# Joining the attention stage of a decoder layer with the mLSTM stages in one block of engine programs

### What is the reference?

```python
def decoder_layer(h, p_l, w, mlstm0, conv0, past_kv):
    ...
    xn = rmsnorm(h, g_mix)
    proj = xn @ w_in
    ...
    i_pre = (mi + b_if[:M_HEADS]).astype(f32)
    log_f = jax.nn.log_sigmoid((mf + b_if[M_HEADS:]).astype(f32))
    hm, C, n, m = mlstm_chunkwise(mq..., mk..., mv..., i_pre, log_f, C0, n0, m0)
    ym = jax.nn.sigmoid(mo) * hm.reshape(B, T, M_WIDTH).astype(h.dtype)
    xc = cc * cx
    full = jnp.concatenate([conv0.astype(xc.dtype), xc], axis=1)
    conv = sum(conv_w[j] * full[:, j:j + T] for j in range(CONV_K))
    yc = cb * conv
    ...
    ys = stick_breaking(q, keys, vals, b_sb, ...)      # prompt: no past; decode: paged keys
    ...
    branches = jnp.stack([ym, yc, ys], axis=2)
    pb = jnp.einsum('btnw,nwd->btnd', branches, w_branch)
    g = jax.nn.sigmoid(gates.reshape(B, T, N_BRANCH, D_MODEL))
    h = h + jnp.einsum('btnd,de->bte', g * pb, w_out)
    ...
```

### Which lines change?

The five programs of `stick_breaking_prompt` are no longer run in a block of their own: they become plain functions that are returned and called ahead of the mLSTM stages in the last block. ScalarE no longer waits for its stores to land; SyncE and VectorE do, inside `project_mlstm`, before they first write to homes that the attention stage still uses. The gate weights `w_if` and `w_if2` are allocated after the other small tiles. SyncE issues the load of `w_if` and that of the next block's raw weights ahead of that wait, and the page table behind it. GpSimd clears the attention's semaphores at the start of `mlstm_prompt`. The diff is shown without the lines in which only the indentation changes.

```diff
@@ stick_breaking_prompt
-        with nc.Block() as block:
-            @block.sync
-            def _(sp):
+        def sync(sp):
...
             sp.wait_ge(s["tails_ready"], 1)
             sp.dma_start(io["conv_prompt"][0, 0, :, :], tail_rows[0:2, :]).then_inc(s["tails_out"], 16)
             sp.dma_start(io["conv_sample"][0, :, 1, :], tail_rows[2:2 + B, :]).then_inc(s["tails_out"], 16)
             sp.wait_ge(s["tails_out"], 32)
-            @block.tensor
-            def _(pe):
+        def tensor(pe):
...
-            @block.scalar
-            def _(act):
+        def scalar(act):
...
             send_conv(H - 1)
             send_y(2 * H - 1)
-                for i in range(2):
-                    act.wait_ge(y_sent[i], 16 * H)
-                act.wait_ge(s["conv_sent"], 16 * H)
-                act.wait_ge(s["gate_sent"], 16 * H)
+            act.wait_ge(s["tails_ready"], 1)
-            @block.vector
-            def _(dve):
+        def vector(dve):
...
-            @block.gpsimd
-            def _(pool):
+        def gpsimd(pool):
...
     k.blocks = base + H * NB
+    k.attention = s
+    k.attention_sent = (s["conv_sent"], s["gate_sent"], *y_sent)
+    return dict(sync=sync, gpsimd=gpsimd, tensor=tensor, scalar=scalar, vector=vector)
@@ project_mlstm
-        w_if = k.sb(ctx, "w_if", [P, KD, 2 * H])
-        w_if2 = k.sb(ctx, "w_if2", [P, KD, 2, 2 * H], F32R)
         raw = k.sb(ctx, "if_raw", [P, TB + 1, 2 * H])
...
         m_prev = k.sb(ctx, "m_prev", [P, TB + 1, H])
+        w_if = k.sb(ctx, "w_if", [P, KD, 2 * H])
+        w_if2 = k.sb(ctx, "w_if2", [P, KD, 2, 2 * H], F32R)
...
+        def wait_attention(eng):
+            for sent in k.attention_sent:
+                eng.wait_ge(sent, 16 * H)
+
         def sync(sp):
-            sp.dma_start(table[:, :], io["page_table"].rearrange("b g -> (b g)").unsqueeze(0)).then_inc(s["table_in"], 16)
             sp.dma_start(w_if[:, :, :], w_in[:, :, C_IF:C_IF + 2 * H],
                          allow_slow_non_contiguous=True).then_inc(s["w_in"], 16)
+            load_weights(k, sp, base + 1, 1, w_in[:, :, C_MQ + P:C_MQ + 2 * P])
+            wait_attention(sp)
+            sp.dma_start(table[:, :], io["page_table"].rearrange("b g -> (b g)").unsqueeze(0)).then_inc(s["table_in"], 16)
             sp.wait_ge(s["table_in"], 16)
...
-            with sp.Fori(0, B - 1) as q:
+            pages(0, 0)
+            load(base + 2, 0, 2)
+            pages(0, 1)
+            with sp.Fori(1, B - 1) as q:
                 load(base + q * 2 + 1, 1, q * 2 + 1)
                 pages(q, 0)
                 load(base + q * 2 + 2, 0, q * 2 + 2)
@@ project_mlstm, vector
             nc.vector.tensor_tensor(w_if2[:, :, 1, :], w_if[:, :, :], w_if2[:, :, 0, :].bitcast(F32),
                                     ALU.subtract).then_inc(s["w_ready"], 1)
+            wait_attention(dve)
+            dve.wait_ge(k.attention["tails_out"], 32)
@@ mlstm_prompt
         def gpsimd(pool):
+            pool.wait_ge(k.prob_ready, 1)
+            k.clear_semaphores(pool, k.attention_sems)
             split_ahead(k, pool, base, TB * NB)
...
     k.blocks = base + TB * NB
+    k.release(k.attention_sems)
@@ hybrid_layer
-            stick_breaking_prompt(k, s_T, v_tok, w_in[:, :, C_MQ:C_MQ + P])
-        k.old_sems = list(k.phase_sems)
+            k.old_sems = list(k.phase_sems)
+            attention = stick_breaking_prompt(k, s_T, v_tok, w_in[:, :, C_MQ:C_MQ + P])
+            k.attention_sems = k.phase_sems[len(k.old_sems):]
...
         with nc.Block() as block:
             @block.sync
             def _(sp):
+                attention["sync"](sp)
                 first["sync"](sp)
                 second["sync"](sp)
                 third["sync"](sp)
```

More of the change, by code:

```diff
@@ L498, in stick_breaking_prompt @@
         y_sent = [k.sem(ctx, f"sb_y_sent{i}") for i in range(2)]
-        with nc.Block() as block:
-            @block.sync
-            def _(sp):
[L502 to L509, removed]
-            @block.tensor
-            def _(pe):
[L513 to L553, removed]
-            @block.scalar
-            def _(act):
[L557 to L613, removed]
-                for i in range(2):
-                    act.wait_ge(y_sent[i], 16 * H)
-                act.wait_ge(s["conv_sent"], 16 * H)
-                act.wait_ge(s["gate_sent"], 16 * H)
-            @block.vector
-            def _(dve):
[L621 to L636, removed]
-                        masked, start = behind[:, 512 - n * P:512], 1.0
-                    else:
-                        masked, start = behind[:, 0:1].to_broadcast([P, 512]), left[:, hi:hi + 1]
-                    nc.vector.tensor_tensor_scan(left[:, lo:hi][:, ::-1], keep[:, u % 2, 0:n * P][:, ::-1], masked[:, ::-1],
-                                                 start, ALU.mult, ALU.max).then_inc(s["left_ready"], 1)
-                    if FIRST[u]:
-                        dve.wait_ge(s["beta_masked"], NFIRST[u] + 1)
-                    else:
-                        dve.wait_ge(s["beta_ready"], u + 1)
-                    dve.wait_ge(s["left_ready"], u + 1)
-                    nc.vector.tensor_tensor(prob[:, u % 2, 0:n * P], prob[:, u % 2, 0:n * P], left[:, lo + 1:hi + 1],
-                                            ALU.mult).then_inc(s["prob_ready"], 1)
[L650 to L653, removed]
-                    nc.vector.tensor_copy(y_out[:, e % 2, :], y[:, :]).then_inc(s["y_read"], 1)
-                def convolve(j, tap):
-                    weight = k.conv_w[:, tap, j:j + 1]
-                    if tap == 2:
-                        dve.wait_ge(s["cx_ready"], j + 1)
-                        nc.vector.tensor_scalar(conv, cx[:, 2:2 + TT], weight, None, ALU.mult)
-                        nc.vector.tensor_copy(tails[:, j, :], cx[:, T:T + 2 + B])
-                    else:
-                        nc.vector.scalar_tensor_tensor(out=conv[:, 0:T], in0=cx[:, tap:tap + T], scalar=weight,
-                                                       in1=conv[:, 0:T], op0=ALU.mult, op1=ALU.add)
-                        nc.vector.scalar_tensor_tensor(out=conv[:, T:TT], in0=k.conv_state[:, j, tap::2],
-                                                       scalar=weight, in1=conv[:, T:TT], op0=ALU.mult, op1=ALU.add)
-                    dve.drain()
-                leave(0)
-                for slot in range(H * SLOTS):
-                    j, e = divmod(slot, SLOTS)
-                    if slot + 1 < NU:
-                        leave(slot + 1)
-                    if slot - 1 in HALF_END:
-                        read_y(HALF_END.index(slot - 1))
-                    if e == 6:
-                        dve.wait_ge(k.acc_free, (base + j * NB + 2) * NCH + NCH)
-                        nc.vector.tensor_tensor(cx[:, 2:2 + TT], proj[:, 0, :], proj[:, 1, :], ALU.mult).then_inc(s["cx_ready"], 1)
-                    if 7 <= e <= 9:
-                        convolve(j, 9 - e)
-                        if e == 9:
-                            dve.sem_inc(s["cx_read"], 1)
-                    if e == 10:
-                        dve.wait_ge(k.acc_free, (base + j * NB + 3) * NCH + NCH)
-                        nc.vector.tensor_tensor(conv, conv, proj[:, 2, :], ALU.mult).then_inc(s["conv_ready"], 1)
-                read_y(2 * H - 1)
-                dve.wait_ge(s["tails_turned"], 1)
-                nc.vector.tensor_copy(tail_rows[:, :], z[0:2 + B, 0, :]).then_inc(s["tails_ready"], 1)
-            @block.gpsimd
-            def _(pool):
-                def mask_beta(u):
-                    h, i, kb, n = UNITS[u]
-                    pool.wait_ge(s["beta_ready"], u + 1)
-                    nc.gpsimd.affine_select(out=prob[:, u % 2, (n - 1) * P:n * P], in_=prob[:, u % 2, (n - 1) * P:n * P],
-                                            compare_op=ALU.is_gt, fill=0.0, base=0, pattern=[[-1, P]],
-                                            channel_multiplier=1).then_inc(s["beta_masked"], 1)
-                mask_beta(0)
-                for slot in range(H * SLOTS):
-                    n, c = divmod(slot, NCH)
-                    if c == 0:
-                        split_weights(k, pool, base + n + 1, (n + 1) % 2, (base + n + 1) // 2)
-                    if slot + 1 < NU and FIRST[slot + 1]:
-                        mask_beta(slot + 1)
@@ new lines, in sync @@
+        def sync(sp):
+            for n in range(1, H * NB):
+                j, b = divmod(n, NB)
+                load_weights(k, sp, base + n, n % 2, w_in[:, :, cols[b] + j * P:cols[b] + (j + 1) * P])
+            load_weights(k, sp, base + H * NB, 0, then)
+            sp.wait_ge(s["tails_ready"], 1)
+            sp.dma_start(io["conv_prompt"][0, 0, :, :], tail_rows[0:2, :]).then_inc(s["tails_out"], 16)
+            sp.dma_start(io["conv_sample"][0, :, 1, :], tail_rows[2:2 + B, :]).then_inc(s["tails_out"], 16)
+            sp.wait_ge(s["tails_out"], 32)
@@ new lines, in tensor, with scores, turn, values @@
```

(176 more changed lines are left out.)

### Where does the old version spend its time?

The page is one execution under the profiler, slowest core; times in us unless marked ns, Lnnn a source line. Parts: engine busy times, 40 slices in busy tenths (PEclk is TensorE's granted clock), DMA queues, the critical chain, the costliest instruction groups (busy, mean ns, idle before and its releaser), DMA issues. The chain is left out here.

```text
span 2071.3 us, 34579 instructions
## 1 busy us (share of the span) xinstructions
PE 2030.5 (98%) x12933; PEld 1982.7 (96%) x12933; DVE 877.9 (42%) x1444; ACT 435.7 (21%) x842; POOL 659.0 (32%) x427
## 2 busy tenths in 40 slices
PE   7999999999999999999999999999999999999998
PEld 6999999989998999999999999999999999999997
DVE  4110544444457666553566443213312321345556
ACT  4111333321111222222232132002101200221312
POOL 5322232222222222223455232323323232332434
PEclk8999999999999999999999999999999999999999
DMA  7231122114443454577655111111111111111313
GB/s 196 73 94 49 37 63 70 57 57 139 122 122 102 133 172 142 148 117 230 190 147 178 47 42 51 48 44 51 41 51 41 51 48 43 51 41 51 102 49 126
DMA packets 248697, 187.18 MB, mean 90 GB/s; under 512 B 18836, under 2 KB 221664, under 8 KB 248226
## 3 DMA queue, kind: packets, MB, share of 16 engines
q1 hardware_dynamic: 239490, 168.04, 29.0%
q10 hardware_dynamic: 9120, 17.93, 2.7%
HBM read 152.90 MB, written 33.06 MB: 90 GB/s over the span
## 5 line engine op out<-in xcount | busy, mean ns | idle before, releaser
L142 PE MATMUL acc<-x_hi,w_hi 128*128 128x344 f32 x2496 | 813.3, 326 | 6.8 <-PEq L499 3.5
L142 PE MATMUL acc<-x_hi,w_lo 128*128 128x344 f32 x2496 | 800.0, 321 | 0.0
L142 PE MATMUL acc<-x_lo,w_hi 128*128 128x344 f32 x2496 | 799.7, 320 | 0.0
L112 POOL TENSOR_SCALAR w_hi<-w_raw 128x1024 fp32r<-128x1024 f32 (+1 forms) x176 | 181.4, 1030 | 1197.8 <-PE acc L142 1039.7
L142 PEld LDWEIGHTS acc<-x_hi,w_hi 128*128 128x128 f32 x2496 | 471.9, 189 | 14.8 <-issue 9.6
L142 PEld LDWEIGHTS acc<-x_lo,w_hi 128*128 128x128 f32 x2496 | 471.6, 189 | 1.9 <-issue 1.9
L142 PEld LDWEIGHTS acc<-x_hi,w_lo 128*128 128x128 f32 x2496 | 471.4, 189 | 0.0
L115 POOL TENSOR_TENSOR w_lo<-w_raw,w_hi 128x1024 fp32r<-128x1024 f32 (+1 forms) x176 | 409.4, 2326 | 14.7
L142 PE MATMUL acc<-z_hi,w_hi 128*128 128x344 f32 x768 | 245.9, 320 | 0.0
L142 PE MATMUL acc<-z_hi,w_lo 128*128 128x344 f32 x768 | 245.3, 319 | 0.0
L142 PE MATMUL acc<-z_lo,w_hi 128*128 128x344 f32 x768 | 245.1, 319 | 0.0
(11 more groups left out here) (296 smaller groups left out, 2106.1 us busy)
## 6 DMA issues: line engine op xcount, KB each, us to landing
w_raw<-in_w_in SPq DMA_DIRECT2D x64, 512.0 KB, 4.4
page<-in_cache_k SPq DMA_DIRECT2D x64, 256.0 KB, 2.8
page<-in_cache_v SPq DMA_DIRECT2D x64, 256.0 KB, 2.7
w_raw<-in_w_up SPq DMA_DIRECT2D x32, 512.0 KB, 4.0
w_raw<-in_w_down SPq DMA_DIRECT2D x32, 512.0 KB, 4.1
merge_gate<-merge_gates SPq DMA_DIRECT2D x22, 516.0 KB, 3.9
merge_gates<-gate_out ACTq DMA_DIRECT2D x18, 516.0 KB, 4.0
w_raw<-in_w_ple_gate SPq DMA_DIRECT2D x16, 512.0 KB, 4.1
```

The lines of the kernel that those rows point to most:

```text
L112: nc.gpsimd.tensor_scalar(k.w_hi[:, par, 0:kb, :], k.w_raw[:, par, 0:kb, :], 1.0, 1.0, ALU.mult, ALU.mult).then_inc(k.w_rounded, 1)
L142: mm = k.nc.tensor.matmul(k.acc[:, c, 0:CW], w[:, par, i, :], x[:, i, cols], start=(i == 0 and j == 0), stop=(i == kb - 1 and j == 2))
```

### How long did it take before?

| | before |
|---|---|
| time, median of 3 (lowest to highest) | 2064.96 us (2063.34 to 2065.56) |
| profiled execution: time, span | 2073.09 us, 2071.3 us |
| PE busy | 2030.5 us (98%) |
| DVE busy | 877.9 us (42%) |
| POOL busy | 659.0 us (32%) |
| ACT busy | 435.7 us (21%) |
| granted TensorE clock, mean | 0.992 of full speed |
| projection matmuls (x_hi by w_hi), mean of one | 326 ns |

### What happened to the run time?

Run time stayed within half a per cent, down by 0.17%.

The changed kernel took 2063.12 us (median of 20 executions, 2060.34 to 2066.77), the kernel before 2066.26 us beside it. The ratio is 0.9983, with a 95% interval of 0.9976 to 0.9990: 3.5 us less, between 2 and 5. In a later set of runs it took 2063.92 us against 2065.99, a ratio of 0.9989 (0.9980 to 0.9999). It is faster, by less than 0.2%.

The account below looks back on a forecast made before the run. TensorE, busy for 98% of the span, was taken to bound the kernel. The terms -3.5 (stop), -2.8 (half clock) and +0.5 (wait for `q_own`) summed to -5.8 us; forecast 2059.3 us, range 2056.8 to 2063.0.

Parts of the forecast that it names:

- TensorE sets the end, so its stop is worth its full length: Joint between attention and mLSTM programs: TensorE's gap of 3.47 us lies on the path and goes, -3.5 us.
- Another 2.8 us for the half clock behind the stop: First projection chunk behind the joint: 6.57 us at half clock against 3.77 for the second, so 2.8 us more saved.
- Some 0.5 us lost to a wait for `q_own`: After two projection chunks, at about 462.7 us, TensorE waits for `q_own`, estimated ready at 463.2: 0.5 us given back.
- The split of the next block's weights: Behind the joint: split ending at 467.87 gets about 1 us earlier, TensorE arrives at about 467.9, so nearly even.
- Clearing the semaphores later costs nothing on the path: Start of `mlstm_prompt`: clearing the attention's semaphores falls on GpSimd, idle two thirds of the span; no term in the sum.
- A fall of over 0.2%: Whole kernel: the outcome faster by over 0.2%, chance 0.71.
- a case given 0.24: Whole kernel: the outcome of a time within 0.2% of the time before, chance 0.24.

### Why was the prediction right in its direction and too large in its size?

**The main cause.** The kernel is faster because TensorE no longer stops at the joint between the attention and the mLSTM stages. In a clean pair of executions, one of each kernel, that both kept the full clock there, the way from the transposes of the tails to the end of the first projection chunk was 8.12 us before and 4.40 us after, 3.72 us less, and the spans differed by 3.8 us. With one wait for the attention's stores put back on TensorE, and all else as changed, the kernel took 2067.03 us, the time of the kernel before (ratio 1.0000, 0.9991 to 1.0010), where the change alone stood at 0.9983 (up to 0.9990) and 0.9989 (up to 0.9999). The stop was then 3.10 us, as against 3.46 and 3.47 with the meeting of all engines: most of it is the landing of the stores.

**TensorE sets the end, so its stop is worth its full length: right.** All other engines are busy for under half of the time, and in that clean pair the spans moved by 3.8 us as TensorE's joint did by 3.72. The stop was priced at 3.47 us; the distance that went is 3.72, as the first matmul now also overlaps the last transposes (it starts 0.35 us after them, where they are recorded as 0.60 us long).

**Another 2.8 us for the half clock behind the stop, counted as lost each time: this is the step that failed.** TensorE's granted clock had been 0.50 of full speed behind the stop, and the price of it was read from that one execution. The sum allowed 6.3 us for stop and clock; the medians moved by 3.1 us on one set of runs and 2.1 on another. A second execution of the same kernel before showed the same stop, 3.46 us, and a granted clock of 1.00 behind it; with the wait for the stores put back alone, the clock over the first chunk averaged 0.70 and 1.55 us were lost; the execution that the prediction was read from lost 6.57 - 4.05 = 2.52 us, since even at full clock the first chunk takes 4.05 us and not the 3.77 of the second. The mean of the three is 1.4 us, half of the term, and the timed runs leave less than that (more on that at the end of this part). The term is real in kind: with 15 stops in the attention stage, each of the eleven of 3.3 to 5.2 us was followed by a slow stretch and none of the four of 1.74 us, and filling the stops with matmuls gave 12.4 us back (19.6 with the filling's own cost counted), though one rest of 1.73 us that the filling left was followed by a slow stretch too.

The Trainium skill, in TensorE: Matmul & The Clock Gate, section "What's actually happening", says that TensorE's clock is gated to half depending on how busy the engine has been, and that the count of slow matmuls at the start of a kernel varies from run to run. These traces show half clock and loss varying in the same way behind a stop in the middle of a kernel: 2.52, 1.55 and 0 us lost behind stops of 3.47, 3.10 and 3.46 us.

**Some 0.5 us lost to a wait for `q_own`, an operand that is made once the gate weights have come: it didn't come.** `q_own` was ready 0.89 us ahead of its matmul. The load of the gate weights was issued at 456.35 us, 3.6 us behind the start of the transposes where it had been 4.0, and VectorE could use it 2.26 us later, where it had taken 3.92. In the kernel before, VectorE's first use of the weights, issued at 458.61, was this:

```profile
462.53 0.20 DVE L923 CAST w_if<-w_if 128x64 fp32r<-128x64 f32 x1 [6.45 <-DMA w_if<-in_w_in]
```

The first gain was foreseen, the second not, and it isn't the new order of the loads: in the new order, with the wait for the stores put back on TensorE, it took 4.17 us (issued at 456.40, used at 460.57), and in the old order, with TensorE kept busy 2.9 us longer, 2.34 (458.66 and 461.00). What shortens it stays open. Without this term the forecast would have been a fall of 6.3 us, so leaving it out makes the miss larger, not smaller.

The split of the next block's weights was called nearly even with TensorE's arrival. It ended at 464.69, 1.06 us ahead of that block's first matmul at 465.75. The forecast's own figures said as much: a split 1 us earlier than 467.87, and TensorE there at 467.9.

**Clearing the semaphores later costs nothing on the path: right.** GpSimd sat idle 3.1 us longer ahead of one split for it, 11.83 us instead of 8.74, and TensorE never waited for that split.

**The predicted time.** 2059.3 us was forecast, 5.7 below the time before (the terms add up to 5.8, which gives 2059.2); the ratios put the change at 2061.4 to 2062.7 us on the same base. That lies inside the range of 2056.8 to 2063.0; the median itself, 2063.12, measured beside a base that came out 1.3 us higher, is 0.1 us above its upper end. A fall of over 0.2% was given 0.71; it was 0.17% and 0.11%, a case given 0.24. That the time lies in the range at all is due to the range's width. With the clock's term at 1.4 us the forecast would have been 3.7 + 1.4 = 5.1 us, still more than either interval holds (up to 5.0 and 4.1 us), while the stop alone, 3.7, lies inside both.

**What stays open.** The share of the clock in the timed gain is not resolved. Three traces at the joint say 1.4 us on average, which by an estimate lowers the mean granted clock by 0.0007 (2.8 us at half clock in 2065). But over whole executions the clocks hardly differ: 0.9951 over 53 executions of the kernel before and 0.9950 over 31 of the changed one, each mean with a standard error of 0.0002. Either the half clock is rarer at the joint than in three traces, or it turns up elsewhere when it stays away there. Both kernels have places for that. A stop of 3.1 us for split weights, some 530 us behind the joint, was followed by a slow stretch in four of six traces. The windows of 4 us behind it differ between the two executions of the kernel before (the granted clock is the last number but two):

```profile
992.15:996.15 4.00, 4.00 (x17) 4.00 (x18) 2.05 (x2) 1.36 (x2) 3.92 (x3) 0.64 0.11 43
```

```profile
986.57:990.57 4.00, 4.00 (x25) 4.00 (x26) 2.05 (x2) 1.43 (x2) 3.92 (x3) 1.00 0.06 24
```

And some 110 us behind the joint, 18 matmuls with operands of 16x8, 2.07 us in all and without a stop, were followed by a granted clock of 0.57 in two of the six traces and 1.00 in four. Telling the two apart needs more traces of the same two kernels.

### What carries over to other kernels?

Where one engine sets the time, a meeting of all engines, with the landing of the stores that it waits for, costs that engine its full length, here 3.7 us of 2065, even when that engine has no use for the stores; let the engine with the long work run on, and put the waits on the engines that reuse the buffers. Price a slow clock behind a stop from several executions, or multiply the stop until it shows in the time, before it goes into a sum in full. And compare two profiles stretch by stretch around the place of the change, not by their spans: here the spans differed by 9.9 us and the medians by 3.

### What did the runs show of the hardware?

- The clock behind a stop is a matter of the execution: a stop of 3.46 or 3.47 us in the same code was followed by a first chunk of 4.05 us in one execution and 6.57 in another. A stop of 3.1 us at a second place was followed by a granted clock of 0.58 to 0.67 over 4 us in four traces and of 1.00 in two.
- The length of the stop doesn't settle it. In one trace, stops of 1.74 us left the granted clock at 1.00 four times in four, and stops of 3.32 to 5.17 us lowered it eleven times in eleven. But a rest of 1.73 us in another trace and a stop of 1.96 us in a third were each followed by a slow stretch (0.70 over the 5.69 us and 0.65 over the 4 us behind them).
- The meeting of the engines has a length of its own: with TensorE kept busy 2.9 us longer, it still idled 2.53 us before its next matmul, and SyncE issued its next load 3.64 us after its last store where it had been 1.89.
- A small strided load, 32 KB of gate weights, was usable 2.26 to 2.34 us after its issue in three traces and 3.92 to 4.22 us in three others. Its place behind or ahead of the page table's load doesn't decide it, as each order shows both. The three slow ones are those in which TensorE had stopped for 3.10 to 3.47 us at the joint; why is not shown.
